# First adaLN modulation pages outside the page ring, later tables and parameters, norm transposes between modulation steps

## The diff under test

The first four pages (the bias page and weight pages 0 to 2 of the first third) leave the ring. They are loaded into buffers that lie idle at that time (the area of the later mixers and the gate buffer), so that the ring begins with weight page 3, and its six slots hold weight pages 3 to 7 and w_in page 0 at once. The expert loads that later count on the same semaphores are told of the extra load. On GpSimd's queue the second part of the constants ("tables") and the parameters of layer 0 are issued after the sixth modulation weight page has been used; before, the tables were issued ahead of the inverse norms and the parameters right after them. The norm transposes of the two streams stand before and after the step of modulation weight page 5. VectorE copies two of the four row pairs of the first modulation out of PSUM, and ScalarE the other two; the transposes count both.

```diff
--- before.py
+++ after.py
@@ -107,6 +107,8 @@
 
 
     pages = []
+    early = [("mod_bias", 0, 0, 0), ("mod", 0, 0, 0), ("mod", 0, 0, 1), ("mod", 0, 0, 2)]
+    N_EARLY = len(early)
 
     def mod_pages(layer, third):
         return [("mod_bias", layer, third, 0)] + [("mod", layer, third, kt) for kt in range(KT)]
@@ -116,7 +118,7 @@
 
     for layer in range(L):
         if layer == 0:
-            pages += mod_pages(layer, 0)
+            pages += mod_pages(layer, 0)[N_EARLY:]
         m = mod_pages(layer, 1)
         pages += w_in_pages(layer, 0, 8) + m[0:2] + w_in_pages(layer, 8, 9) + m[2:3] + w_in_pages(layer, 9, 10)
         pages += m[3:6] + w_in_pages(layer, 10, IN_PAGES) + m[6:]
@@ -334,7 +336,10 @@
         loaded = [sem(f"page_loaded_{i}") for i in range(SLOTS)]
         ring_sem = {0: 3, 1: 4, 10: 5, 12: 0, 13: 1, 15: 2}
         moe_loaded = [loaded[ring_sem[i]] if i in ring_sem else sem(f"moe_loaded_{i}") for i in range(MOE_SLOTS)]
-        ring_loads = [len(range(ring_sem[i], n_pages, SLOTS)) if i in ring_sem else 0 for i in range(MOE_SLOTS)]
+        EARLY_SLOTS = (2, 3, 4, 5)
+        assert not set(EARLY_SLOTS) & set(ring_sem)
+        ring_loads = [len(range(ring_sem[i], n_pages, SLOTS)) if i in ring_sem else int(i in EARLY_SLOTS)
+                      for i in range(MOE_SLOTS)]
         moe_used = sem("moe_used")
         const_in, x_in, params_in, final_g_in = sem("const_in"), sem("x_in"), sem("params_in"), sem("final_g_in")
         const_set = sem("const_set")
@@ -405,10 +410,16 @@
             return page_at[key] % SLOTS
 
         def page(key):
+            if key in early:
+                k = early.index(key)
+                return area[:, PAGE * (k - 1):PAGE * k] if k else arena[:, at_gates:at_gates + PAGE]
             return ring[:, slot_of(key), :]
 
         def wait_page(eng, key):
 
+            if key in early:
+                eng.wait_ge(moe_loaded[EARLY_SLOTS[early.index(key)]], 16)
+                return
             n = page_at[key]
             eng.wait_ge(loaded[n % SLOTS], 16 * (n // SLOTS + 1))
 
@@ -502,6 +513,8 @@
                 else:
                     sp.wait_ge(gu_done, FF * (i + 1))
 
+            for k, key in enumerate(early):
+                sp.dma_start(target(key), source(key)).then_inc(moe_loaded[EARLY_SLOTS[k]], 16)
             for n, key in enumerate(pages):
                 if n >= SLOTS:
                     wait_used(pages[n - SLOTS])
@@ -671,8 +684,9 @@
                 return g.tensor_tensor(x2, tc, td, ALU.add)
 
             load_gains(0)
+            rstd(0)
+            pool.wait_ge(mod_used, KT - 2)
             pool.dma_start(const[:, table:], io["constants"][:, table:]).then_inc(tables_in, 16)
-            rstd(0)
             load_params(0)
             pool.dma_start(router[:, :, 0:E], io["moe_router"][0].rearrange("(k p) e -> p k e", p=P)).then_inc(params_in, 16)
 
@@ -785,7 +799,7 @@
 
             def mod_turn(i):
 
-                pe.wait_ge(mod_rows, i + 1)
+                pe.wait_ge(mod_rows, i + 2)
                 for j in range(4):
                     ins = turn(ps[:, 7, P * j:P * j + P], mod_row[:, 0, P * j:P * j + P], ident)
                 ins.then_inc(mod_turned, 1)
@@ -1409,12 +1423,13 @@
             pe.wait_ge(cond_ready, 1)
             for layer in range(L):
                 if layer == 0:
-                    mod_steps(0, 0, KT + 1)
+                    mod_steps(0, 0, 6)
+                    norm_turn(0, 0)
+                    mod_steps(0, 6, 7)
+                    norm_turn(0, 1)
+                    mod_steps(0, 7, KT + 1)
                     pe.wait_ge(const_in, 16)
                     mod_turn(0)
-                if layer == 0:
-                    norm_turn(0, 0)
-                    norm_turn(0, 1)
                 mixers_one(layer)
                 pe.wait_ge(pick_ready, 2 * 4)
                 mixers_two(layer)
@@ -1441,7 +1456,7 @@
 
                 act.wait_ge(mod_used, KT * (i + 1))
                 act.wait_ge(mod_bias_used, i + 1)
-                for q in range(4):
+                for q in range(2 if i == 0 else 0, 4):
                     gate = 2 * (i % 3) + q // 2 in (2, 5)
                     ins = a_.copy(mod_row[32 * q:32 * q + 2, int(gate), :], ps[32 * q:32 * q + 2, 7, :])
                 ins.then_inc(mod_rows, 1)
@@ -1973,6 +1988,12 @@
                 if layer == 0:
                     norm_rows(0, 0)
                     norm_rows(0, 1)
+                    dve.wait_ge(const_set, 1)
+                    dve.wait_ge(mod_used, KT)
+                    dve.wait_ge(mod_bias_used, 1)
+                    for q in range(2):
+                        ins = v.tensor_copy(mod_row[32 * q:32 * q + 2, 0, :], ps[32 * q:32 * q + 2, 7, :])
+                    ins.then_inc(mod_rows, 1)
                     gather_scale(0, 0)
                     norm_spread(0, 0)
                     norm_spread(0, 1)
```

## The program it belongs to

```python
def modulation(cond, w_mod, b_mod):
    m = (jax.nn.silu(cond) @ w_mod + b_mod).reshape(-1, 1, 6 * D_MODEL)
    return jnp.split(m, 6, axis=-1)

def trunk_layer(x, mod, g1, g2, lp, ffn, ctx):
    sh1, sc1, gt1, sh2, sc2, gt2 = mod
    mix, new_ctx = token_mixer(rmsnorm(x, g1) * (1 + sc1) + sh1, lp, ctx)   # starts with h @ lp['w_in']
    x = x + gt1 * mix
    x = x + gt2 * ffn(rmsnorm(x, g2) * (1 + sc2) + sh2)
    return x, new_ctx
```

## The kernel as it stood

| | |
|---|---|
| median of 3 runs | 1588.71 us (1584.16 to 1592.33) |
| profiled execution: time / span | 1588.19 us / 1585.5 us |
| mean granted TensorE clock | 0.979 |
| PE / DVE / ACT / POOL busy | 1519.8 / 304.2 / 163.1 / 122.7 us |
| HBM traffic over the span | 490.5 MB moved, 309 GB/s |
| chain of waits, share by engine | PE 91%, DVE 5%, ACT 2%, DMA 2%, issue 1% |

### Its profile

One profiled execution on the slowest core, in us unless ns is written; L12 is line 12 of the kernel. 1 busy time (PEld: TensorE's weight loads), 2 busy tenths in 40 slices (PEclk: granted clock), 3 DMA queues, 4 the chain that ended last, 5 costly groups with the idle time before them and its releaser, 6 DMA issues.

```text
span 1585.5 us, 32221 instructions
## 1 busy us (share of the span) xinstructions
PE 1519.8 (96%) x15028; PEld 840.0 (53%) x15029; DVE 304.2 (19%) x646; ACT 163.1 (10%) x378; POOL 122.7 (8%) x204
## 2 busy tenths in 40 slices
PE   3999899999999997999999999999999999999995
PEld 0877447777768764554543444344344434443443
DVE  0256421000012564212111011001101110110132
ACT  1222231000012224110000000000000000000000
POOL 6031203000000310001000000000000000000100
PEclk8999899999999999999999999999999999999997
DMA  9647936444425476679999999999999999999980
GB/s 335 200 150 289 367 138 199 149 160 160 159 80 186 163 267 219 278 301 397 394 416 417 406 416 416 405 416 405 416 417 404 416 417 406 414 413 415 404 336 29
DMA packets 121030, 490.54 MB, mean 309 GB/s; under 512 B 10390, under 2 KB 56118, under 8 KB 114742
## 3 DMA queue, kind: packets, MB, share of 16 engines
q1 hardware_dynamic: 113436, 469.32, 76.0%
q0 software_dynamic: 7456, 19.11, 3.5%
HBM read 478.13 MB, written 10.26 MB: 308 GB/s over the span
## 4 chain that ended last, share of the span: by engine, by line
PE 91%; DVE 5%; ACT 2%; DMA 2%; issue 1%; POOL 0%; DVEq 0%; POOLq 0%
PE ps L1319 36%; PE ps L1355 18%; PE ps L1173 9%; PE ps L835 7%; PE ps L1181 4%; PE ps L1139 4%; PE ps L783 3%; DMA arena<-in_w_mod 1%; PE ps L817 1%; PE ps L1153 1%; PE ps L1161 1%; DVE o_scratch L1770 1%; PE ps L882 1%; PE ps L998 1%; DMA cond_raw<-in_c 1%
## 5 line engine op out<-in xcount | busy, mean ns | idle before, releaser
L1319 PE MATMUL ps<-arena,scratch 128*32 128x448 f32 x6144 | 580.1, 539 | 0.8 <-ACT scratch L1628 0.8
L1319 PEld LDWEIGHTS ps<-arena,scratch 128*32 128x32 f32 x6144 | 204.8, 110 | 368.3 <-issue 365.0
L1355 PE MATMUL ps<-arena,scratch 128*32 128x256 f32 x5376 | 294.5, 379 | 0.0
L1355 PEld LDWEIGHTS ps<-arena,scratch 128*32 128x32 f32 x5376 | 175.2, 110 | 118.4 <-issue 3.8
L835 PE MATMUL ps<-arena,hT 128*128 128x256 f32 (+1 forms) x704 | 153.5, 376 | 0.0
L1173 PE MATMUL ps<-hT,arena 128*128 128x256 f32 x640 | 141.1, 379 | 0.0
L2075 DVE TENSOR_TENSOR scratch<-scratch,ps 128x448 f32<-128x448 f32 x48 | 29.8, 621 | 574.5 <-ACT scratch L1645 574.5
L835 PEld LDWEIGHTS ps<-arena,hT 128*128 128x128 f32 x704 | 130.6, 190 | 17.8 <-issue 1.1
L1173 PEld LDWEIGHTS ps<-hT,arena 128*128 128x128 f32 x640 | 121.6, 190 | 24.2 <-issue 8.6
L1645 ACT ACTIVATE scratch<-ps 128x448 f32<-128x448 f32 x48 | 26.2, 545 | 606.6 <-PE ps L1319 606.6
L783 PE MATMUL ps<-arena 128*32 128x512 f32 x384 | 56.7, 695 | 10.8 <-DMA arena<-in_w_mod 10.8
(11 more groups left out here) (370 smaller groups left out, 834.1 us busy)
## 6 DMA issues: line engine op xcount, KB each, us to landing
arena<-in_moe_w_gate SPq DMA_DIRECT2D x128, 896.0 KB, 18.0
arena<-in_moe_w_up SPq DMA_DIRECT2D x128, 896.0 KB, 19.3
arena<-in_moe_w_down SPq DMA_DIRECT2D x128, 896.0 KB, 19.7
arena<-in_w_mod SPq DMA_DIRECT2D x48, 1024.0 KB, 6.5
arena<-in_w_in SPq DMA_DIRECT2D x20, 1024.0 KB, 6.7
arena<-in_ffn_w_gate SPq DMA_DIRECT2D x11, 1024.0 KB, 5.3
arena<-in_ffn_w_up SPq DMA_DIRECT2D x11, 1024.0 KB, 7.9
arena<-in_ffn_w_down SPq DMA_DIRECT2D x11, 1024.0 KB
```

The lines of the kernel that those rows point to most:

```text
L1319: ins = mm(ps[32 * g:32 * g + 32, 2 * t + w, 0:GW], e_h[:, kt, 32 * t:32 * t + 32], moe_slot((kind, n, kt))[:, GW * g:GW * g + GW], start= ...
L1355: ins = mm(y_part(q, t), e_hidT[n % 2][:, t, 32 * r:32 * r + 32], moe_slot(("down", n, j))[:, QUARTER * i:QUARTER * i + QUARTER], start=(n ...
```

## Expected

HBM was taken to bound the kernel until 34.6 us, then a serial tail, then TensorE's projection. Starting the projection 10.5 us earlier, less about 4 us given back, nets 6.5 us: 1582 us, between 1576.5 and 1588.5.

## On the chip

The kernel needs nearly the same time, 0.44% more.

The changed kernel takes 1594.14 us (median of 20 runs, 1588.25 to 1601.24), the kernel before 1587.63 us (20 runs): ratio 1.0044, 95% interval 1.003 to 1.0059. It is slower, by about 7 us. The profiled execution took 1591.05 us (span 1588.0), 3 us less than the median, so its trace shows less of the loss than a typical run has.

What follows compares the result with a forecast made beforehand.

Steps and rivals of the forecast that it cites:

- The gain at the start: Modulation to projection: shorter serial tail and split copying start the projection 10.5 us earlier, about 4 us of it given back.
- The step that failed: Experts' stage: later loads are released by use and the stage, full at 409 GB/s, moves as a whole, keeping the gain.
- The projection could begin 10.5 us earlier: Projection start, from 45.67 us to near 35 us, through moved loads, norm transposes between pages and copying on two engines.
- some 5: Modulation: last page used some 5 us earlier, as 5.8 us of table and parameter loads move behind most pages.
- copying the rows on two engines: Serial tail after modulation: two engines halve the 2.34 us of copying, 1.2 us less.
- the spread: Tail before the projection: stream 0's spread, formerly beside stream 1's transposes, is now waited for, costing about 1.5 us.
- About 4 us are given back to the w_in pages: Projection's first pages: moved 2 MB meets w_in loads; third page wanted at 38.5 us, engines owe bytes until 42.
- Net 6.5 us earlier: Whole kernel: the earlier projection start of 10.5 us less about 4 us given back, lasting to the end.
- Strongest way to the other side: Projection: queue-sharing stalls return all 10.5 us, late tables cost another 3 us: 1592 us; slower had chance 0.08.

## Looking back

### Why the prediction was wrong

The forecast was 1582 us, 0.4% faster; measured were 1594.14 us against 1587.63, ratio 1.0044 (1.003 to 1.0059). The gain at the start came about as forecast; a loss in the experts' stage, which the forecast put at nothing, was larger.

**The main cause.** The first load of an expert page waits for fixed slots of the page ring, and a page's slot is its place in the list modulo 6. Taking four pages out of the ring moved every page by two slots, so that this wait now falls on the last pages of w_out, the weights of the output projection just ahead of the experts. The expert loads start at 660.3 us instead of 620.5, and TensorE enters the experts' stage 18.5 us behind the first load instead of 65.5. It then has to wait for a page eight times, 0.25 to 1.7 us each, 6.0 us together, and the stage takes 884.7 us instead of 875.1. With the slots of the unchanged kernel turned by two and nothing else, that kernel took 1597.71 us, ratio 1.0065 (1.0046 to 1.0084); with only the wait put in front of its first expert load, 1598.33 us, ratio 1.0069 (1.0049 to 1.009). With the slots of the changed kernel turned back, that kernel took 1581.2 us, ratio 0.996 (0.994 to 0.9979), close to the forecast of 1582 us, and the stage 875.1 us again.

**The step that failed** is the sentence that later loads are released by use and that the experts' stage moves as a whole, so that the gain lasts to the end. The loads are released by use, but by the use of whatever page lies in the slot, and the change altered that. It was in the code: the wait names slots 3 and 4, the length of the list fixes what they hold at its end, 117 and 113 leave different remainders by 6. The profile before also showed how thin the reserve is: the stage takes 352.3 MB (384 pages of 896 KB) in 875.1 us, 403 GB/s, and HBM then already delivered 409 GB/s between 720 and 1540 us; after the change, with pages wanted sooner than they came, it delivered 412. That is a surplus of 2%, as an estimate 20 us of loading over the whole stage. Buffers for 18 pages, 16.5 MB, are 40 us of loading at 412 GB/s. Before, they were all full when TensorE came: the DMA engines stood idle from 684 us to its start at 686.05. After, the 18.5 us brought 6.9 MB, and the missing 9.6 MB are, as an estimate, 23 us of loading. The eighteenth load shows the same: 16.3 us ahead of TensorE before, 1.4 us behind it after.

**"The projection could begin 10.5 us earlier"** was right: 9.8 us (45.67 to 35.84), the last modulation step ended 5.2 us earlier against "some 5". The other terms were a little too good: copying the rows on two engines brought the transposes 0.9 us closer to that step instead of 1.2 (2.55 us of idle time before, 1.65 after), and TensorE waits 2.2 us for the spread instead of 1.5. One trace does not fix the start to the microsecond: with the slots turned back, which changes nothing in this part of the program, the projection began at 38.05 us, 7.6 us earlier than before, with no wait for pages after that, and its first four pages ended at 67.60 us against 68.22.

**"About 4 us are given back to the w_in pages"** was right in size, 4.6 us, by luck. The forecast put the third w_in page's arrival at 42 us, by 6.2 MB at 368 GB/s from 25 us on, and its use at 38.5. The 27.79 us of the projection's first group are four pages for two streams, 3.5 us for a page and a stream, and not eight pages at 1.7 us. With 3.5 us the third page is wanted near 42 us, and the same sum gives nothing back. In the trace it came at 47.2 us. Only 2.3 of the 4.6 us are waits for w_in pages (1.28 and 1.00). Most of the rest, 1.9 us, lies in the first 16 matmul records, 5.38 us where the mean of the group before is 3.47; the granted clock was 0.72 from 36 to 42 us, after TensorE had stood still from 33.6 to 35.8. Nor did the 2 MB merely change places with the w_in pages: with tables and parameters issued early again, in the kernel with the slots turned back, the four pages ended at 72.91 us instead of 67.60 (one trace each).

**"Net 6.5 us earlier"** describes the change without the shifted slots: TensorE reached the router, just ahead of the experts, 7.2 us earlier in the changed kernel and 5.9 us earlier with the slots turned back, where the median was 7.4 us lower than that of the kernel before.

**"Strongest way to the other side"** looked for the loss among the first loads, where 1592 us would have come from stalls in the projection. The time was near by luck, the place wrong: those stalls are 2.3 us.

The two traces account for 9.6 us of loss against 7.2 of gain. The medians ask for more, some 13 us between the changed kernel and the same with the slots turned back. What the medians have beyond the traces goes with the granted clock. Over the 20 runs of the changed kernel the time falls as the mean clock rises: the four at 0.975 to 0.977 took 1597.3 to 1601.2 us, the three at 0.985 and 0.986 took 1588.3 to 1591.1. The profiled run had 0.985, the median is 0.982. Runs at 0.982 or 0.983 took 1592.2 us in the mean (seven runs) in the changed kernel and 1582.7 (three runs) with the slots turned back, 9.5 us apart, which agrees with the traces. Why the clock differs from run to run stays open.

The Trainium skill, "DMA: Bandwidth & Descriptors", section "Specifications", gives 435 GB/s as the ceiling of the fabric through which the DMA engines reach SBUF and about 358 GB/s as the HBM share of a core; the trace has 409 to 412 GB/s over 820 us on the one core in use, above the second and below the first. By the larger figure of that page, as an estimate, 352.3 MB would take 810 us, and the stage would seem to have 65 us in hand; by the measured 412 GB/s they take 855 us, stores and gathers not counted, and the stage has at most 20. The measured rate decides.

### What to carry to other kernels

If a ring's slot is a page's place modulo the number of slots, the length of the list is part of every wait that names a slot: adding or removing pages at one end moves waits at the other. Let such waits name the page, or check after the change which page each of them falls on. Where a long stage streams at 98% of what memory delivers, as here, how full its buffers are when it begins can cost more than the work ahead of it gains: 9.6 us against 7.2. Compare in the two traces when the stage's first loads are issued and how far ahead of their use they are.

### What was not expected of the hardware

A loss of lead shows late and in small pieces. In the three kernels whose first expert load came 40 to 48 us later, TensorE ran the first 285 us of the stage without a wait. From the half expert of the first wait on (963.77 us in the changed kernel), TensorE waited 0.25 to 0.8 us once in six of ten half experts, and 1.7 and 1.2 us near 1516 us, in the last one.

TensorE can be late although no row says "wait". After a pause of 2.2 us the first 16 records of the projection took 5.38 us instead of 3.47, at a granted clock of 0.72 in that stretch. With the slots turned back and the tables loaded early, the clock was 0.50 from 36 to 42 us and 0.53 from 42 to 48 us, and the 128 records took 30.42 us without a wait among them; in the kernel before, at 0.80 from 42 to 48 us, they took 27.79.
